# Differential attention's weights transposed by DMA instead of TensorE, with neighbouring steps moved, in a two-layer decoder trunk

### What does this kernel compute?

```python
def _diff_attention(q1, q2, k1, k2, v, lam):      # mixer B, 4 heads of 64
    ...
        p1 = _masked_softmax(jnp.einsum('bhqd,bhkd->bhqk', q1b, k1).astype(jnp.float32) * scale, mask)
        p2 = _masked_softmax(jnp.einsum('bhqd,bhkd->bhqk', q2b, k2).astype(jnp.float32) * scale, mask)
        p = p1 - lam * p2
        return jnp.einsum('bhqk,bhkd->bhqd', p.astype(v.dtype), v)
...
    for l in range(DEPTH):
        xn = _rms_norm(x, attn_norm_g[l])
        ... = jnp.split(xn @ w_in[l], split_at, axis=-1)
        o_a, o_b, o_c, o_d = ...                 # the four mixers
        for i, o in enumerate((o_a, o_b, o_c, o_d)):
            g = jax.nn.sigmoid(xn @ w_gate[l, i] + b_gate[l, i])
            term = g * (_merge_heads(o) @ w_branch[l, i])
            merged = term if merged is None else merged + term
        x = x + merged @ w_out[l]
        hn = _rms_norm(x, ffn_norm_g[l])
        x = x + (jax.nn.silu(hn @ w_ffn_gate[l]) * (hn @ w_ffn_up[l])) @ w_ffn_down[l]
```

### What was edited?

Mixer B's weights go the way of A, C and D: two maps form one deal, one transposing transfer and one join, with buffers of their own. TensorE's transposes of them and ScalarE's copies out are gone. The scores of C (`Csm`) go from chunk 35 to 37, and with them its weights' later steps; the build of the compression's blocks (`cbuild`) goes from 29 to 28; B's products with V, D's deal and join and a few others move by one to three chunks; gate results (`zg`) rank a little later, B's softmax (`Bp`) earlier.

```diff
-TURNS = [("A", 0), ("A", 1), ("C", 0), ("C", 1), ("D", 0), ("D", 1), ("D", 2), ("D", 3)]
-TURN_P = (21, 22, 43, 47, 52, 53, 55, 56)
-TURN_AT = {33: "C", 40: "D"} | {CHUNKS.index(("ffn", j, 3)) + 9: j for j in range(N_FFN)}
+TURNS = [("A", 0), ("A", 1), ("B", 0), ("B", 1), ("C", 0), ("C", 1), ("D", 0), ("D", 1), ("D", 2), ("D", 3)]
+TURN_P = (21, 22, 32, 40, 44, 47, 52, 53, 55, 56)
+TURN_AT = {33: "C", 41: "D"} | {CHUNKS.index(("ffn", j, 3)) + 9: j for j in range(N_FFN)}
...
-    "sig": (49, 53, 57, 57), "o": (23, 45, 48, 58), "subln": 40, "prep": (13, 18, 25), "ngate": 25, "Aq": 6,
+    "sig": (49, 53, 57, 57), "o": (23, 46, 48, 58), "subln": 41, "prep": (13, 18, 25), "ngate": 25, "Aq": 6,
...
-    "Bsm": (22, 22, 30, 30), "Bp": (22, 25, 30, 32), "Bpt": (25, 28, 33, 34), "Bpv": (28, 30, 35, 37), "Bo": 38,
-    "Cdeal": 24, "Cjoin": 30, "Csm": (35, 35), "Cp": (35, 38), "Cpdeal": (36, 39), "Cpjoin": (41, 45), "Cpv": (46, 46), "Dc": 27,
-    "cbuild": 29, "ck": 30, "cks": 33, "kcprep": 34, "kct": 38, "cr": 35, "cs": 40, "cp": 40,
-    "cpt": 43, "cpv": 51, "Ddeal": 31, "Djoin": 35, "Dsm": (42, 42, 46, 46), "Dp": (42, 42, 46, 47),
+    "Bsm": (22, 22, 30, 30), "Bp": (22, 25, 30, 32), "Bpdeal": (25, 33), "Bpjoin": (29, 36), "Bpv": (30, 30, 38, 38), "Bo": 39,
+    "Cdeal": 24, "Cjoin": 30, "Csm": (37, 37), "Cp": (37, 40), "Cpdeal": (38, 41), "Cpjoin": (43, 45), "Cpv": (46, 46), "Dc": 27,
+    "cbuild": 28, "ck": 30, "cks": 33, "kcprep": 34, "kct": 38, "cr": 35, "cs": 41, "cp": 41,
+    "cpt": 44, "cpv": 51, "Ddeal": 33, "Djoin": 36, "Dsm": (42, 42, 46, 46), "Dp": (42, 42, 46, 47),
...
-    "x0": 0, "f0": 0, "m0": 0, "proj": 4, "zg": 4, "merge": 2, "xadd": 0.5, "act": 4,
+    "x0": 0, "f0": 0, "m0": 0, "proj": 4, "zg": 4.3, "merge": 2, "xadd": 0.5, "act": 4,
...
-    "Bp": 5.5, "smul": 2, "Apdeal": 0.2,
+    "Bp": 4.2, "smul": 2, "Apdeal": 0.2, "Bpdeal": 0.2, "deal": 5,
...
+        p_halves.append(place("p_halves_b", [P, 2, 2, 384], U16, at=zg_at + 24 * D_MODEL))
+        p_halves_t.append(place("p_halves_t_b", [P, 2, 2, 384], U16, at=zg_at + 8 * D_MODEL))
...
-            return k if k < 2 else 2 + k % 2
+            return k if k < 2 else 4 if TURNS[k][0] == "B" else 2 + k % 2
...
-                    for s in range(3):
-                        mm = pe.transpose(att[:, TP, s * P:(s + 1) * P], e_map(e)[:, s * P:(s + 1) * P], ident)
...
-                src = ("pt" if mixer == "B" else "pjoin", (mixer, m))
+                src = ("pjoin", (mixer, m // 2 if mixer == "B" else m))
...
-                elif kind == "pt":
-                    act.wait_ge(att_done.sem, att_done.at(l, step))
-                    pb = pt_free(l, step)
-                    act.activation(ptb[:, pb, :], att[:, TP, 0:384], copy).then_inc(read_act.now(step), 1)
...
-                                pool.wait_ge(dve_misc.sem, dve_misc.at(l, ("p", a)))
-                            if k > 1:
+                                pool.wait_ge(dve_misc.sem, dve_misc.at(l, ("p", ("B", 2 * a[1] + 1) if a[0] == "B" else a)))
+                            if a == ("B", 1):
+                                pool.wait_ge(s_pturn[(k - 1) % 2], p_turned(l, TURNS[k - 1]))
+                            elif k > 1:
                                 pool.wait_ge(s_pturn[k % 2], p_turned(l, TURNS[k - 2]))
...
-                                e = e_of(("sm", a))[0][i]
+                                e = 2 * i if a[0] == "B" else e_of(("sm", a))[0][i]
```

More of the change, by code:

```diff
@@ L99 @@
 PAIRS = {"A": 2, "B": 4, "C": 2, "D": 4}
-MAPS = {"A": 0, "B": 4, "C": 0, "D": 0}
 def own_transpose(step):
@@ L124 @@
 RANK = {
-    "x0": 0, "f0": 0, "m0": 0, "proj": 4, "zg": 4, "merge": 2, "xadd": 0.5, "act": 4,
+    "x0": 0, "f0": 0, "m0": 0, "proj": 4, "zg": 4.3, "merge": 2, "xadd": 0.5, "act": 4,
     "split": 5, "Dp": 6, "cpv": 3.5, "sig": 4.5, "Cpv": 3, "cbuild": 1.5, "kct": 2,
     "x": 0.5, "Bpv": 4.5, "ck": 3.5, "cs": 3.5, "prep": 0.5, "Csm": 3, "Dpv": 4.5,
-    "lambda": 2.5, "stats": 1.5, "subln": 6, "Bsm": 4, "Bpt": 6, "ngate": 1.5, "Cp": 3.5, "kcprep": 2, "f": 4,
-    "Bp": 5.5, "smul": 2, "Apdeal": 0.2,
+    "lambda": 2.5, "stats": 1.5, "subln": 6, "Bsm": 4, "ngate": 1.5, "Cp": 3.5, "kcprep": 2, "f": 4,
+    "Bp": 4.2, "smul": 2, "Apdeal": 0.2, "Bpdeal": 0.2, "deal": 5,
 }
@@ L158, in steps @@
                 put(PLAN[mixer + kind][n], kind, (mixer, n))
-        for m in range(MAPS[mixer]):
-            for kind in ("pt", "pv"):
-                put(PLAN[mixer + kind][m], kind, (mixer, m))
+        for n in range(2 if mixer == "B" else 0):
+            for kind in ("pdeal", "pjoin"):
+                put(PLAN["B" + kind][n], kind, ("B", n))
+        for m in range(4 if mixer == "B" else 0):
+            put(PLAN["Bpv"][m], "pv", ("B", m))
     put(PLAN["Bo"], "o", "B")
@@ L190, in name_of @@
         return a[0] if a[0] in "oh" or a[1] else a[0] + "0"
-    if kind in ("sm", "p", "pt", "pv", "pdeal", "pjoin"):
+    if kind in ("sm", "p", "pv", "pdeal", "pjoin"):
         return a[0] + kind
@@ L277, in banks_of @@
         return (S0,)
-    if kind in ("qk", "pt", "kct", "cpt", "cr", "ck"):
+    if kind in ("qk", "kct", "cpt", "cr", "ck"):
         return (TP,)
@@ L304, in e_of @@
     first = 4 + 2 * n if mixer == "D" and n < 2 else 2 * (n % 2)
-    return (first, first + 1), ("pt" if mixer == "B" else "pdeal", (mixer, n))
+    return (first, first + 1), ("pdeal", (mixer, n // 2 if mixer == "B" else n))
 E_STEPS = keys("sm")
@@ L313, in pt_slots @@
     kind, a = step
[L314 to L319, removed]
+    return 2 * (a[1] % 2), 2 * (a[1] % 2) + 1
+PT_USES = [[s for s in keys("pjoin") if s[1][0] != "A" and slot in pt_slots(s)] for slot in range(4)]
 def pv_step(s):
-    return ("pv", s[1])
+    return ("pv", ("B", 2 * s[1][1] + 1) if s[1][0] == "B" else s[1])
 def trunk_kernel(nc, x, x_t, w_in, w_gate, w_branch, w_out, w_ffn, w_ffn_down,
@@ L603, in turn_p @@
                 if k > 1:
-                    sp.wait_ge(pjoined.sem, pjoined.at(l, ("pjoin", TURNS[k - 2])))
+                    sp.wait_ge(pjoined.sem, pjoined.at(l, ("pjoin", TURNS[k - 1 if step == ("B", 1) else k - 2])))
                 sp.dma_start_transpose(p_halves_t[p_buffer(k)][:, :, :, :].rearrange("p i s (b q) -> p (i s b) q", q=P),
@@ L830, in scores, with transpose_cp @@
                         score_matmuls(l, maps)
-            def transpose_p(l, step):
+            def transpose_cp(l, step):
                 bank_free(l, step)
[L834 to L841, removed]
-                    for s in range(3):
-                        mm = pe.transpose(att[:, TP, s * P:(s + 1) * P], e_map(e)[:, s * P:(s + 1) * P], ident)
+                pe.wait_ge(dve_misc.sem, dve_misc.at(l, ("cp", None)))
+                for t in range(NT):
+                    mm = pe.transpose(att[:, TP, t * P:(t + 1) * P], cpb[:, t, :, :], ident)
                 mm.then_inc(att_done.now(step), 1)
@@ L855, in times_v @@
                 if mixer == "B":
-                    pb, v0 = pt_slots(src)[0], DFV + m * HD
+                    pb, v0 = m, DFV + m * HD
                     for t in range(NT):
@@ L904, in _ @@
                             scores(l, step)
-                        elif kind in ("pt", "cpt"):
-                            transpose_p(l, step)
+                        elif kind == "cpt":
+                            transpose_cp(l, step)
                         elif kind == "pv":
```

### Where does the old version spend its time?

The page is one execution under the profiler, slowest core; times in us unless marked ns, Lnnn a source line. Parts: engine busy times, 40 slices in busy tenths (PEclk is TensorE's granted clock), DMA queues, the critical chain, the costliest instruction groups (busy, mean ns, idle before and its releaser), DMA issues.

```text
span 821.1 us, 10986 instructions
## 1 busy us (share of the span) xinstructions
PE 814.9 (99%) x4012; PEld 669.6 (82%) x4012; DVE 571.7 (70%) x837; ACT 474.3 (58%) x709; POOL 291.9 (36%) x301
## 2 busy tenths in 40 slices
PE   9999999999999999999999999999999999999998
PEld 6888878888888888888888888788788888888886
DVE  5696888868765666655455868898697666666542
ACT  6877655794465555443457785567944645545441
POOL 0079875305203433220000899563070043322100
PEclk9999999999999999999999999999999999999999
DMA  9957768684558778775566757768745698777751
GB/s 329 307 145 226 234 181 223 178 255 142 192 187 237 214 213 210 220 221 181 171 201 230 194 180 219 219 191 208 228 154 187 209 219 213 224 230 208 215 187 70
DMA packets 125766, 169.40 MB, mean 206 GB/s; under 512 B 62865, under 2 KB 65169, under 8 KB 125457
## 3 DMA queue, kind: packets, MB, share of 16 engines
q1 hardware_dynamic: 125424, 168.43, 69.2%
q10 hardware_dynamic: 288, 0.27, 0.1%
HBM read 153.47 MB, written 1.05 MB: 188 GB/s over the span
## 4 chain that ended last, share of the span: by engine, by line
PE 86%; DVE 7%; ACT 4%; issue 2%; DMA 1%; SPq 0%; ACTq 0%; DVEq 0%
PE acc L726 80%; DVE w_lo L1198 3%; ACT eb L1026 2%; PE att L869 1%; ACT w_hi L968 1%; PE att L773 1%; PE att L805 1%; DMA p_halves_t<-p_halves 1%; DVE zg L1232 1%; PE att L890 1%; PE acc L805 1%; DVE eb L1345 1%; DVE cblk L1399 0%; DVE eb L1366 0%; DVE za L1328 0%
## 5 line engine op out<-in xcount | busy, mean ns | idle before, releaser
L1198 DVE TENSOR_TENSOR w_lo<-w_raw,w_hi 128x1024 fp32r<-128x1024 f32 (+1 forms) x276 | 366.6, 1340 | 150.9 <-ACT w_hi L968 148.0
L726 PE MATMUL acc<-w_hi,xt 128*128 128x512 f32 (+1 forms) x1728 | 431.3, 391 | 0.1
L968 ACT ACTIVATE w_hi<-w_raw 128x1024 fp32r<-128x1024 f32 (+1 forms) x275 | 286.2, 1051 | 162.3 <-PE acc L726 153.9
L726 PEld LDWEIGHTS acc<-w_hi,xt 128*128 128x128 f32 x1728 | 319.6, 188 | 65.6 <-ACT w_hi L962 0.8
L726 PE MATMUL acc<-w_lo,xt 128*128 128x512 f32 (+1 forms) x864 | 229.8, 388 | 0.0
L726 PEld LDWEIGHTS acc<-w_lo,xt 128*128 128x128 f32 x864 | 162.0, 188 | 32.7
L1602 POOL COPY hid_t<-hid_halves_t 128x512 uint16<-128x512 uint16 x44 | 34.9, 821 | 96.9 <-DMA hid_halves_t<-hid_halves 82.5
L1593 POOL COPY hid_halves<-hid 128x512 uint16<-128x512 uint16 x44 | 45.6, 1065 | 63.5 <-DVE hid L1277 63.5
L1550 POOL COPY p_halves<-eb 128x768 uint16<-128x768 uint16 x24 | 30.0, 1279 | 97.7 <-DVE eb L1334 60.5
L1463 POOL TENSOR_SCALAR small<-small 128x2 f32<-128x2 f32 (+3 forms) x12 | 8.9, 738 | 149.0 <-ACT sq_dump L1066 134.2
L1610 POOL TENSOR_TENSOR merged<-merged,prod 128x1024 f32<-128x1024 f32 x10 | 32.5, 3255 | 57.9 <-DVE prod L1249 57.1
(11 more groups left out here) (175 smaller groups left out, 717.6 us busy)
## 6 DMA issues: line engine op xcount, KB each, us to landing
w_raw<-in_w_ffn SPq DMA_DIRECT2D x88, 512.0 KB, 4.3
w_raw<-in_w_gate SPq DMA_DIRECT2D x64, 512.0 KB, 4.1
w_raw<-in_w_ffn_down SPq DMA_DIRECT2D x44, 512.0 KB, 4.0
w_raw<-in_w_in SPq DMA_DIRECT2D x39, 512.0 KB, 5.2
w_raw<-in_w_branch SPq DMA_DIRECT2D x16, 512.0 KB, 4.5
w_raw<-in_w_out SPq DMA_DIRECT2D x16, 512.0 KB, 3.3
bg<-in_b_gate SPq DMA_DIRECT2D x8, 512.0 KB, 5.1
w_raw<-in_w_in SPq DMA_DIRECT2D x8, 396.0 KB, 4.3
```

Source lines behind the costliest of these rows:

```text
L726: return pe.matmul(acc[bank0 + t][:, 0:N], x_part[:, k0 + k, t * P:(t + 1) * P], w_part[:, k, 0:N], start=first, stop=last)
L968: act.activation(w_hi[:, n % WR, :, 0:N], w_raw[:, n % RAW, :, 0:N], copy).then_inc(s_hi, 1)
L1198: dve.tensor_tensor(w_lo[:, n % WR, :, 0:N], w_raw[:, n % RAW, :, 0:N], w_hi[:, n % WR, :, 0:N].bitcast(F32), ALU.subtract).then_inc(s_lo, 1)
```

### How fast was the old version?

| | |
|---|---|
| time, median of 3 runs | 823.14 us (823.13 to 823.63) |
| profiled execution: its time | 822.9 us |
| profiled execution: its span | 821.1 us |
| TensorE (PE) matmul busy | 814.9 us, 99% |
| TensorE weight load (PEld) | 669.6 us, 82% |
| VectorE (DVE) | 571.7 us, 70% |
| ScalarE (ACT) | 474.3 us, 58% |
| GpSimd (POOL) | 291.9 us, 36% |
| TensorE clock granted | full throughout |
| HBM read | 153.47 MB, 188 GB/s with the writes |

### What did the forecast say?

The prediction took TensorE to bound the kernel where the change acts: 2.6 us of removed transposes plus 1.2 us of waits gave 3.8 us, less 0.2 us for new waits, so 3.6 us saved: 819.5 us, range 816.8 to 823.0.

### Faster or slower?

Change in run time: +0.55%.

The change made the kernel slower: 827.42 us (median of 4 runs, 826.65 to 829.05) against 823.13 us before, a ratio of 1.0055 with a 95% interval of 1.0038 to 1.0073. The profiled execution took 827.41 us with a span of 825.6 us, 4.5 us more than before.

A forecast was written before the change was run, and what follows sets the result against it.

The forecast's parts named there:

- TensorE bounds the kernel where the change acts: From 80 to 110 us TensorE is busy 9.40 to 10.00 of 10 us, so only its own work or waits save time.
- The removed work: Mixer B's 24 fp32 transposes of differential weights leave TensorE: 2.0 us by starts, 4.0 us busy, taken as 2.6 us.
- the eight groups: Mixer B's transposes on TensorE, four groups of three per layer, each worth 0.25 us by starts, 2.0 us together.
- the 1.2 us of waits: TensorE's waits on VectorE's `eb` at mixer B's transposes, 1.2 us, were to go and be added to the gain.
- The other shifts: Block-sparse scores and compression move without adding TensorE work; 0.2 us counted against the gain for small new waits.
- GpSimd's added 4.3 us: Per layer, GpSimd deals each pair of mixer B's maps with two copies of 1.075 us each, off TensorE.
- ScalarE's changed copies: Per layer, four copies (1.9 us) become four joins (4.2 us), while ScalarE loses 3.6 us of waiting for the transposes.
- The strongest way to the other side: GpSimd's extra work delays block-sparse preparation and joins; TensorE stops some 3 us per layer, 825.5 us; slower had chance 0.10.

### Why was the prediction wrong?

The kernel was predicted to become faster, 819.5 us, and took 827.42 us against 823.13 us.

**The main cause.** The time is set by when ScalarE ends the join of the weights of C's second pair of heads (its second map) in each layer, and the change makes that join later: by 2.9 us in the first layer (149.57 to 152.50 us). Before, the products with these weights started 1.5 us after the join's end (151.07 us); with the change, 0.05 us after it (152.55 us). Besides, 0.45 us of TensorE's own work, the transposes of the outputs, moved from ahead of these products to behind them. So TensorE lost 2.9 - 1.5 + 0.5 = 1.9 us there, as its next mark shows (the compressed branch's products with `ptc`, 167.09 to 169.01 us), and 4.5 us by the second layer (573.12 to 577.65 us), which is the whole difference of the spans. In all eleven kernels measured the end follows that mark by 248.0 us, and in all nine that have C's joins at the later chunks the products start within 0.06 us of the join's end.

TensorE's own stops ahead of the join did not set the time in the first layer. With the change it stopped 0.6 and 2.1 us between 90 and 120 us, reached C's products at 151.66 us, and the join held it only 0.2 us longer than its work. With C's scores put back in their old chunks it reached them 0.8 us earlier (150.82 us), waited that much longer, and came to `ptc` at 169.00 us, as with the change. In the second layer the join itself came 1.5 us earlier there (559.66 against 561.16 us), and that is the whole gain of that kernel.

Why the join is late, from ScalarE's timeline of the first layer. Before:

```profile
133.55 0.31 ACT L1154 ACTIVATE csc<-csc 128x128 f32<-128x128 f32 x1 [4.74 <-DVE csc L1418]
...
134.72 1.97 ACT L1101 ACTIVATE ptb<-p_halves_t 128x768 uint16<-128x768 uint16 x2
...
144.34 1.04 ACT L968 ACTIVATE w_hi<-w_raw 128x1024 fp32r<-128x1024 f32 x1
145.40 0.38 ACT L1108 ACTIVATE ptc<-att 128x256 f32<-128x256 f32 x1
145.68 2.00 ACT L968 ACTIVATE w_hi<-w_raw 128x1024 fp32r<-128x1024 f32 x2
147.58 1.99 ACT L1101 ACTIVATE ptb<-p_halves_t 128x768 uint16<-128x768 uint16 x2
```

After:

```profile
137.08 0.31 ACT L1144 ACTIVATE csc<-csc 128x128 f32<-128x128 f32 x1 [3.50 <-DVE csc L1408]
...
145.41 1.04 ACT L962 ACTIVATE w_hi<-w_raw 128x1024 fp32r<-128x1024 f32 x1
146.36 2.01 ACT L1091 ACTIVATE ptb<-p_halves_t 128x768 uint16<-128x768 uint16 x2
148.20 1.07 ACT L962 ACTIVATE w_hi<-w_raw 128x1024 fp32r<-128x1024 f32 x1
149.29 0.38 ACT L1098 ACTIVATE ptc<-att 128x256 f32<-128x256 f32 x1
149.57 1.05 ACT L962 ACTIVATE w_hi<-w_raw 128x1024 fp32r<-128x1024 f32 x1
150.52 1.98 ACT L1091 ACTIVATE ptb<-p_halves_t 128x768 uint16<-128x768 uint16 x2
```

Two things add up. Moved from chunk 41 to 43, C's first join (2.0 us) no longer runs at 134.72 us, right behind an idle stretch of ScalarE, but behind mixer D's exponentials, straight ahead of the second join: the sequence from the `w_hi` copy to the end of the second join takes 7.09 us (145.41 to 152.50) instead of 5.23 us (144.34 to 149.57). And the sequence starts 1.07 us later. With all moves made but mixer B left on TensorE, the sequence already took 7.07 us (144.55 to 151.62) and the kernel 824.66 us, 1.5 us more than before: that part is the retiming's. In spans it is 1.9 us of the 4.5 us. No run put the first join back alone, so that its place makes this part is read from ScalarE's timeline and not shown by a run of its own. Nor is the retiming's cost a fixed term: with C's steps alone moved, on the kernel before, the time was 834.94 us, because a late deal of C held SyncE's list for 14.0 us and the weight chunks behind it.

The other 2.6 us of the spans come with the DMA route, as a later start of that sequence. Steps of VectorE, ScalarE, GpSimd and SyncE that wait for one another lead to it. SyncE loads the weights in order with the transfers: it stood 4.2 us for B's first deal, and ScalarE, which never waited for a weight chunk between 60 and 155 us before, waited 5.7 us for them with the change. And B's second deal, transfer and join now stand ahead of C's exponentials in ScalarE's list. In the second layer the chain that leads to C's second join runs through them (start, length):

```profile
518.50 2.54 POOL p_halves_b L1542 x2
521.06 5.39 DMA p_halves_t_b<-p_halves_b
...
527.40 1.04 ACT ptb L1091
```

No single part carries the 2.6 us: leaving out GpSimd's deals gave 826.07 us, leaving out the transposing transfers 826.15 us, putting the block-sparse scores back 825.92 us, each 1.3 to 1.5 us better than the change. No two of these were taken together, so how they share it stays open.

Point by point:

- *TensorE bounds the kernel where the change acts, so its removed work and waits are time saved.* This step failed. Busy 9.40 to 10.00 of 10 us was true, but VectorE was busy 57.70 us of the 64 us from 86 to 150 us in the kernel before, and the join stood only 1.5 us ahead of its use. Even the removed groups had such a bound: the fourth of each layer began when VectorE's `eb` was ready, after a wait of 0.60 us, and with the transposes cut to one short product, which spared some 0.2 us ahead of it, it began no earlier (110.13 us against 109.94 us). The Trainium skill ("Perfetto Trace Analysis", section "Optimization Strategy") says that the most-contended engine can change over a kernel, and advises following the gaps on it to the semaphore that blocks. This case bears out the advice in part: with the change the gap of 0.91 us at C's products in the second layer leads to the join, but before the change there was no gap there to follow, and the bound showed only as 1.5 us of slack.
- *The removed work is worth 2.6 us, between 2.0 by starts and 4.0 by busy time.* By starts the eight groups come to 2.0 us, and no run measured it better; neither it nor the 1.2 us of waits reached the end.
- *The other shifts add no work to TensorE and cost 0.2 us in small new waits.* This term was mis-sized: the shifts alone cost 1.5 us, and their trace shows it in ScalarE's list.
- *GpSimd's added 4.3 us and ScalarE's changed copies lie off TensorE.* GpSimd's copies took 6.1 us in the first layer and waited 4.3 us for VectorE, and ScalarE waited 7.4 us for the transfers. They are off TensorE and yet lead to the join that it waits for.
- *The strongest way to the other side, slower by over 0.2% with a chance of 0.10: GpSimd delays the block-sparse mixer, TensorE stops some 3 us per layer at its scores, 825.5 us.* The place was right and the size near (2.1 us per layer at those scores), the releaser was not: VectorE's read of gate result 2, done 0.21 us before they start. And that stop is not what the end paid for: read ahead of one weight split, gate result 2 released the scores 1.2 us earlier in the first layer, and the kernel took 828.70 us.

### What carries over to other kernels?

An engine at 99% does not bound a stretch alone: ask of each transfer, join or bank that it waits for how early it is ready. Where that slack is 1.5 us, taking work off the busy engine ahead of it gains at most that, and moving a 2 us step on a helper engine out of its idle time can cost more. To find the cause of a change spread over many waits, take two marks per trace, the end of a helper's last step and the start of the first instruction that needs it, and see in which kernels the one follows the other at once. Put the marks next to each other: a distance that spans other work changes when that work moves. Sums of waits mislead, since a wait upstream is often paid from slack.

### What did the runs show of the hardware?

- TensorE's granted clock fell after its 2.14 us stop. The stretches of 2 us behind it, after the change:

```profile
120.00:122.00 2.00, 2.00 (x14) 1.74 (x12) 1.48 (x4) 0.49 (x1) 1.84 (x5) 0.50 1.28 210
122.00:124.00 2.00, 2.00 (x7) 1.57 (x7) 1.98 (x14) 1.10 (x5) 0.77 (x2) 0.66 1.01 254
```

  At 0.50 that is the 1.2 GHz level. From the scores to the transposes of `kcs` it took 5.96 us (119.32 to 125.28) where the second layer took 4.38 us (527.42 to 531.80) after a stop of 2.13 us without a fall. These 1.6 us did not show at the layer's later mark: two kernels without the fall (C's scores put back; no deals) reached the products with `ptc` at the same 169.0 us.
- VectorE's `w_lo` took 1.6 us each (3.19 us for two at 112.37 us) where a copy of halves by GpSimd was under way when it began, and 1.24 us (116.43 us) where it began 0.10 us before GpSimd's next copy. That copy took 1.60 us, where one of the same size begun at 115.98 us and nearly over by then had taken 0.61 us. The Trainium skill ("SBUF — State Buffer", section "Who interferes with whom") says that a VectorE instruction with two inputs in SBUF contends with a GpSimd instruction that reads SBUF; this trace agrees, by these numbers.
- A group of three fp32 128x128 transposes between weight products held TensorE 0.25 to 0.27 us by the starts, and a single product of 16 columns in its place 0.14 us in two of the eight groups and 0.20 to 0.22 us in six. So over half of it is the price of the interruption, not of the columns.
